# Seven block products in place of eight for gate and up of 20 hidden tiles, in an eight-core fp32 decoder trunk

### What is the reference?

```
def rms_norm(x, g):
    xf = x.astype(jnp.float32)
    y = xf * lax.rsqrt(jnp.mean(xf * xf, axis=-1, keepdims=True) + RMS_EPS)
    return (y * g.astype(jnp.float32)).astype(x.dtype)

def swiglu(h, w_in, w_out):
    u = h @ w_in
    gate, up = u[..., :D_FF], u[..., D_FF:]
    return (jax.nn.silu(gate) * up) @ w_out

h = h + 0.5 * swiglu(rms_norm(h, g_ffn1[0]), w_ffn1_in[0], w_ffn1_out[0])
```

### What does the change do?

For the last 20 of the 22 tiles gate and up are no longer computed by eight block products (two halves of the model width x gate and up x two halves of the tokens) but by seven, in Winograd's form. The operands of the products are sums and differences of blocks.

- **Weights.** The seven left operands are half units of 512 columns: three of them blocks as they are, four of them sums or differences that VectorE makes in place in the raw slot (`combine_weights`), each once the split of what it overwrites is done. ScalarE and VectorE split half units: seven of each per tile in place of two whole ones. The ring has the same size and turns by half units (`STEPS`, `FOLLOWS`, `RING_AT`).
- **Stream.** The seven right operands (`xs_hi`, `xs_lo`) are made once: three blocks and four combinations. They need more room, so that the raw slots are 7 during the first FFN; 6 more (`freed_raw`) come behind its last gate and up product.
- **Products.** TensorE makes product j with 4 x 3 matmuls of 264 columns into one bank. A product is added by TensorE onto a bank into which ScalarE has copied another one's result. Per tile: 7 x 12 = 84 matmuls, 4 copies by ScalarE (3 to PSUM, one to SBUF), two silus of half width, and on VectorE two half sums and two half products for the hidden tile.
- **Normalisation first.** Since `rinv` is no longer applied to results, the stream is normalised before it is split. TensorE waits for the squares and makes the column sums ahead of its first product (`WARM` is (0, 0): `keep_warm` issues nothing). The ones for the sums are written by GpSimd rather than fetched. All of `h` is fetched ahead of the weights.
- The first two tiles keep eight block products (`plain_products`), two units each as before, on the normalised stream.

The core of the diff:

```diff
-RAW = 13
+RAW = 7
+FREED = 6
+PLAIN = 2
+WARM = (0, 0)
+PRODUCTS = 7
...
             for k in range(DK):
                 sp.dma_start(h[:, k, :], xT[:, k, :]).then_inc(x_landed[k], 16)
-                if k in FIRST_UNITS:
-                    fetch(FIRST_UNITS.index(k))
-            sp.dma_start(consts[:, :], consts_d).then_inc(consts_landed, 16)
-            for u in range(len(FIRST_UNITS), UNITS):
+            for u in range(UNITS):
                 fetch(u)
+                if u == 4:
+                    sp.dma_start(consts[:, :], consts_d).then_inc(consts_landed, 16)
```

TensorE, a tile of seven products, and what it does ahead of the plain tiles:

```diff
+            def group(b, l, g):
...
+                for j in range(PRODUCTS):
+                    step = STEP[u, j]
+                    pe.wait_ge(lo_ready, step + 1)
+                    if j == 0:
+                        pe.wait_ge(hid_made, 2 * (f - 1))
...
+                    elif j == 2:
...
+                        pe.wait_ge(copied, 4 * g + 1)
+                    elif j == 4:
...
+                        pe.wait_ge(copied, 4 * g + 3)
+                    elif j == 6:
...
+                        pe.wait_ge(copied, 4 * g + 4)
+                    whi, wlo = ring_of(step)
+                    to = bank(n, (A_, Z_, B_, A_, B_, C_, D_)[j])
+                    for k in range(DK // 2):
+                        blk = slice(k * P, (k + 1) * P)
+                        for i, (w, a) in enumerate(((whi, xs_hi), (whi, xs_lo), (wlo, xs_hi))):
+                            mm = nc.tensor.matmul(to, w[:, blk], a[:, j, k, :], start=j < 2 and k == i == 0,
+                                                  stop=k == DK // 2 - 1 and i == 2, skip_group_check=True)
...
+            pe.wait_ge(square_added, DK)
+            column_sums(3)
+            keep_warm(WARM[1])
+            plain_products()
```

ScalarE, a tile:

```diff
+            def group(b, l, g):
...
+                before_result_of(u, 0)
+                act.wait_ge(*done(STEP[u, 0]))
...
+                nc.scalar.activation(bank(n, B_), bank(n, A_), ACT.Copy).then_inc(copied, 1)
+                if l > 0:
+                    hidden(f - 1)
+                act.wait_ge(*done(STEP[u, 1]))
...
+                nc.scalar.activation(gate_s[:, 0:HALF], bank(n, Z_), ACT.Copy).then_inc(copied, 1)
+                before_result_of(u, 1)
+                act.wait_ge(*done(STEP[u, 2]))
+                act.wait_ge(silu_ready, 2 * f)
+                nc.scalar.activation(bank(n, C_), bank(n, B_), ACT.Copy).then_inc(copied, 1)
+                before_result_of(u, 2)
+                before_result_of(u, 3)
+                act.wait_ge(*done(STEP[u, 3]))
+                act.wait_ge(hid_made, 2 * f)
+                nc.scalar.activation(silu_s[:, 0:HALF], bank(n, A_), ACT.Silu).then_inc(silu_ready, 1)
+                before_result_of(u, 4)
+                act.wait_ge(*done(STEP[u, 4]))
...
+                nc.scalar.activation(bank(n, D_), bank(n, B_), ACT.Copy).then_inc(copied, 1)
+                before_result_of(u, 5)
+                before_result_of(u, 6)
+                act.wait_ge(summed, 2 * g + 2)
+                nc.scalar.activation(silu_s[:, HALF:T], gate_s[:, HALF:T], ACT.Silu).then_inc(silu_ready, 1)
```

VectorE, the combinations of the weights, a tile, and the start:

```diff
+            def combine_weights(u, j):
...
+                dve.wait_ge(lo_ready, STEP[u, j] + 1)
+                if j == 0:
+                    dve.wait_ge(*landing(u + 1))
+                    nc.vector.tensor_tensor(a11, a11, a21, ALU.subtract).then_inc(w_combined, 1)
+                    dve.wait_ge(w_combined, 4 * g + 1)
+                    nc.vector.tensor_tensor(a21, a21, a22, ALU.add).then_inc(w_combined, 1)
+                elif j == 1:
+                    nc.vector.tensor_tensor(a21, a22, a11, ALU.subtract).then_inc(w_combined, 1)
+                else:
+                    dve.wait_ge(w_combined, 4 * g + 3)
+                    nc.vector.tensor_tensor(a12, a12, a21, ALU.subtract).then_inc(w_combined, 1)
...
+            def group(b, l, g):
...
+                before_result_of(u, 0)
+                if l > 0:
+                    hidden_rest(f - 1)
+                before_result_of(u, 4)
+                dve.wait_ge(*done(STEP[u, 4]))
...
+                dve.wait_ge(copied, 4 * g + 4)
+                nc.vector.tensor_tensor(up_s[:, HALF:T], bank(n, B_), gate_s[:, 0:HALF], ALU.add).then_inc(summed, 1)
+                before_result_of(u, 5)
+                dve.wait_ge(*done(STEP[u, 5]))
+                dve.wait_ge(silu_ready, 2 * f)
+                nc.vector.tensor_tensor(gate_s[:, HALF:T], bank(n, C_), gate_s[:, 0:HALF], ALU.add).then_inc(summed, 1)
+                before_result_of(u, 6)
...
+                nc.vector.tensor_tensor(hid_s[:, HALF:T], up_s[:, HALF:T], silu_s[:, HALF:T], ALU.mult).then_inc(hid_made, 1)
+                dve.wait_ge(*done(STEP[u, 6]))
+                nc.vector.tensor_tensor(hid_s[:, 0:HALF], bank(n, D_), silu_s[:, 0:HALF], ALU.mult).then_inc(hid_made, 1)
...
+            for k in range(DK):
+                if k + 1 < DK:
+                    normed(k + 1)
+                normed_low(k)
+                if k in (1, 3, 5):
+                    low_steps(2 + k // 2)
+            combine_x(1)
+            combine_x(4)
+            combine_x(2)
+            combined_low(1)
+            combined_low(2)
+            plain_hidden(0)
+            hidden_rest(0)
+            before_result_of(2)
+            combine_x(6)
+            combined_low(4)
+            combined_low(6)
+            before_result_of(3)
+            plain_hidden(1)
```

More of the change, by code:

```diff
@@ L82, with step_of, steps_before, low_count @@
 SPLIT = [u for u in range(POOL_AT) if not O_AT + O_SPLIT <= u < O_AT + DK]
-RANK = {u: i for i, u in enumerate(SPLIT)}
-def last_free(u):
-    return max(v for i, v in enumerate(SPLIT) if i < RING or SPLIT[i - RING] < u)
+STEPS = []
+for _u in SPLIT:
+    if _u in GATES:
+        STEPS += [(_u, _j) for _j in range(PRODUCTS)]
+    elif _u - 1 not in GATES:
+        STEPS.append((_u, None))
+STEP = {s: i for i, s in enumerate(STEPS)}
+RING_AT, FOLLOWS = [], []
+_place, _user = 0, {}
+for _i, (_u, _j) in enumerate(STEPS):
+    _n = 2 if _j is None else 1
+    if _n == 2:
+        _place += _place % 2
+    _at = _place % (2 * RING)
+    RING_AT.append(_at)
+    FOLLOWS.append(max(_user.get(_at + _e, -1) for _e in range(_n)))
+    for _e in range(_n):
+        _user[_at + _e] = _i
+    _place += _n
+def step_of(u, j=None):
+    if (u, j) in STEP:
+        return STEP[u, j]
+    return min(i for i, s in enumerate(STEPS) if s[0] >= u)
+def steps_before(step):
+    n = max(i for i, f in enumerate(FOLLOWS) if f < step) + 1
+    return n
+def low_count(u):
+    if u in GATES:
+        return STEP[u, 5] + 1
+    if u - 1 in GATES:
+        return STEP[u - 1, 6] + 1
+    return STEP[u, None] + 1 if (u, None) in STEP else None
+def drained_by(u):
+    return sum(1 for v in range(u + 1) if v >= 2 * PLAIN and v not in GATES and v - 1 not in GATES)
 COLS_A = D // 2
 PART = COLS_A // 2
-FIRST_UNITS = (0, 2, 5)
 BEHIND = 2
@@ L335, in mask_of, with done, ring_of, source_of @@
             return consts[0:Q, C_MASK + h * Q:C_MASK + (h + 1) * Q]
-        def first_units():
-            for b, nf in enumerate(BLOCKS):
-                for l in range(nf):
-                    yield b, l, BLOCK_AT[b] + 2 * l
+        def done(step):
+            u, j = STEPS[step]
+            if j is None or j == PRODUCTS - 1:
+                return unit_done, u + (1 if j is None else 2)
+            return product_done, (PRODUCTS - 1) * GATES.index(u) + j + 1
+        def ring_of(step):
+            at, half = RING_AT[step] % 2, UNIT // 2
+            cols = slice(0, UNIT) if STEPS[step][1] is None else slice(at * half, (at + 1) * half)
+            return w_hi[:, RING_AT[step] // 2, cols], w_lo[:, RING_AT[step] // 2, cols]
+        def source_of(step):
+            u, j = STEPS[step]
+            half = lambda v, e: raw_of(v)[:, e * (UNIT // 2):(e + 1) * (UNIT // 2)]
+            if j is None:
+                return raw_of(u)[:, 0:unit_cols(u)]
+            return (half(u, 0), half(u + 1, 0), half(u + 1, 0), half(u, 1), half(u, 0), half(u, 1), half(u + 1, 1))[j]
+        def landing(u):
+            return landed[SLOT[u]], 16 * (TAKEN[u] + 1)
+        def bank(l, i):
+            at = (5 * l + i) % 8
+            return psum[at // 2][:, at % 2, 0:HALF]
+        A_, Z_, B_, C_, D_ = range(5)
         FFNS = [(FFN_AT[0], G_FFN2, Q, 2), (FFN_AT[1], G_FFN1B, Q, 4)]
@@ new lines, in combined_high, with plain_silu, hidden @@
+            def combined_high(j):
+                act.wait_ge(x_combined, {1: 1, 2: 3, 4: 3, 6: 4}[j])
+                nc.scalar.activation(xs_hi[:, j, :, :], combination(j), ACT.Copy).then_inc(x_combined_hi, 1)
+            def plain_silu(f):
+                act.wait_ge(unit_done, 2 * f + 1)
+                if f > 0:
+                    act.wait_ge(hid_made, 2 * f)
+                nc.scalar.activation(two(silu_s[:, :]), pair(2 * f), ACT.Silu).then_inc(silu_ready, 2)
+            def hidden(f):
```

(31 more changed lines are left out.)

346 lines of the change are left out of this document (230 added, 116 removed).

### What does the profiler show before the change?

The page is one execution under the profiler, slowest core; times in us unless marked ns, Lnnn a source line. Parts: engine busy times, 40 slices in busy tenths (PEclk is TensorE's granted clock), DMA queues, the critical chain, the costliest instruction groups (busy, mean ns, idle before and its releaser), DMA issues.

```text
span 859.2 us, 13386 instructions; the slowest of 8 cores (854.9 to 859.2 us)
## 1 busy us (share of the span) xinstructions
PE 816.3 (95%) x5669; PEld 672.5 (78%) x5669; DVE 470.4 (55%) x571; ACT 360.0 (42%) x495; POOL 4.1 (0%) x12
## 2 busy tenths in 40 slices
PE   5999999999999999999999999999999999999765
PEld 4999999999999999999998888756665666642111
DVE  4754442344443344466536666759998999930001
ACT  5532221222221122244325444568888988821001
POOL 0000000000000000000000000000000000000000
PEclk9999999999999999999999999999999999999998
DMA  8943233233233213234136233699999999999995
GB/s 262 331 135 89 84 98 99 74 98 96 77 99 92 73 58 98 80 119 121 52 98 197 74 99 103 184 335 330 333 334 327 322 330 337 328 340 322 342 323 194
DMA packets 45306, 160.90 MB, mean 187 GB/s; under 512 B 5288, under 2 KB 5544, under 8 KB 45248
## 3 DMA queue, kind: packets, MB, share of 16 engines
q1 hardware_dynamic: 44800, 159.35, 58.0%
q0 software_dynamic: 288, 0.57, 0.3%
q10 hardware_dynamic: 160, 0.13, 0.0%
HBM read 159.77 MB, written 0.26 MB: 186 GB/s over the span
## 4 chain that ended last, share of the span: by engine, by line
PE 85%; DMA 10%; DVE 3%; ACT 1%; issue 1%; SPq 0%; DVEq 0%
PE pair L404 41%; PE pair L459 15%; PE pair L654 14%; PE pair L678 7%; DMA kv_raw<-weights 4%; DMA raw<-weights 3%; DMA more_raw<-weights 2%; PE pair L603 2%; PE pair L498 1%; PE pair L549 1%; PE pair L759 1%; PE pair L579 1%; PE pair L479 1%; PE pair L555 1%; DVE stats L1204 1%
## 5 line engine op out<-in xcount | busy, mean ns | idle before, releaser
L1054 DVE TENSOR_TENSOR w_lo<-raw,w_hi 128x1024 fp32r<-128x1024 f32 (+1 forms) x154 | 185.8, 1210 | 64.7 <-ACT w_hi L814 61.9
L404 PE MATMUL pair<-x_hi,w_hi 128*128 128x264 f32 x960 | 199.9, 289 | 14.7 <-DVE w_lo L1054 10.2
L814 ACT ACTIVATE w_hi<-raw 128x1024 fp32r<-128x1024 f32 (+1 forms) x154 | 160.5, 1043 | 105.4 <-PE pair L459 72.4
L404 PE MATMUL pair<-x_lo,w_hi 128*128 128x264 f32 x960 | 196.8, 287 | 0.0
L404 PE MATMUL pair<-x_hi,w_lo 128*128 128x264 f32 x960 | 195.8, 285 | 0.0
L404 PEld LDWEIGHTS pair<-x_hi,w_hi 128*128 128x128 f32 x960 | 150.3, 191 | 17.2 <-DVE w_lo L1054 11.6
L404 PEld LDWEIGHTS pair<-x_lo,w_hi 128*128 128x128 f32 x960 | 151.0, 190 | 0.0
L404 PEld LDWEIGHTS pair<-x_hi,w_lo 128*128 128x128 f32 x960 | 151.0, 191 | 0.0
L459 PE MATMUL pair<-hid_hi,w_hi 128*128 128x264 f32 x352 | 71.7, 285 | 0.0
L459 PE MATMUL pair<-hid_lo,w_hi 128*128 128x264 f32 x352 | 71.5, 285 | 0.0
L459 PE MATMUL pair<-hid_hi,w_lo 128*128 128x264 f32 x352 | 71.1, 283 | 0.0
(11 more groups left out here) (176 smaller groups left out, 850.1 us busy)
## 6 DMA issues: line engine op xcount, KB each, us to landing
raw<-weights SPq DMA_DIRECT2D x178, 512.0 KB, 11.1
kv_raw<-weights SPq DMA_DIRECT2D x59, 512.0 KB, 18.8
more_raw<-weights SPq DMA_DIRECT2D x55, 512.0 KB, 18.5
raw<-weights SPq DMA_DIRECT2D x8, 384.0 KB, 3.5
h<-xT SPq DMA_DIRECT2D x8, 264.0 KB, 9.5
consts<-constants SPq DMA_DIRECT2D x1, 752.0 KB, 11.2
scale_row<-pool_scale POOLq DMA_DIRECT2D x2, 128.0 KB, 7.1
final_row<-g_final POOLq DMA_DIRECT2D x2, 128.0 KB, 8.7
```

The lines of the kernel that those rows point to most:

```text
L404: mm = nc.tensor.matmul(psum[at][:, e, 0:HALF], w[:, blk], a[:, k, e * HALF:(e + 1) * HALF], start=(k == 0 and w is whi and a is x_hi), st ...
L814: nc.scalar.activation(w_hi[:, i % RING, 0:n], raw_of(v)[:, 0:n], ACT.Copy).then_inc(hi_ready, 1)
L1054: nc.vector.tensor_tensor(w_lo[:, i % RING, 0:n], raw_of(v)[:, 0:n], w_hi[:, i % RING, 0:n], ALU.subtract).then_inc(lo_ready, 1)
```

### How fast was the old version?

| what | value |
|---|---|
| median of three runs | 865.18 us |
| profiled execution | 861.02 us |
| span of its slowest core, first to last instruction | 859.2 us |
| spans of the eight cores | 854.9 to 859.2 us |
| TensorE matmul busy | 816.3 us, 95% |
| VectorE, ScalarE busy | 470.4 us (55%), 360.0 us (42%) |
| DMA | 160.90 MB, mean 187 GB/s |

### Did it help?

Run time went down by 1.4%.

The kernel after the change takes 853.60 us in the median of four runs (853.16 to 854.17), beside 865.12 us before (864.42 to 867.75). The ratio is 0.9862, with a 95% interval of 0.9840 to 0.9883: faster by 11.5 us, between 10 and 14. Forecast were 853.5 us and 11.7 us.

What follows compares the result with a forecast made beforehand. TensorE was taken to bound the kernel to about 560 us, the weight stream after. Saved 27.4 us in 19 tiles less 15.7 lost at the start gives 11.7: 865.2 to 853.5 us, range 847.5 to 863.

Steps and rivals of the forecast that it cites:

- The bound: Whole kernel: TensorE sets the pace to about 560 us, then the weight stream; first-FFN savings move the end one for one.
- The gain on TensorE: First-FFN tiles: 84 matmuls in place of 96 at 0.1216 us, 10.22 us per tile, 1.46 us less.
- Rival (4): First-FFN tiles: spacing in one bank rises to 0.132 us, 11.1 us per tile, 869 us; chance 0.05.
- VectorE's turn: VectorE's work per first-FFN tile, summed by start distances: 10.24 us, which tiles then take, saving 1.44 us each.
- The tight wait and its slack: In each tile, product 6 waits for ScalarE's fourth copy; about 2 us of slack, filled again during each block's output units.
- The start: Up to tile 2 done: first product at 24 us, tile done at 66.2 against 50.45, a loss of 15.7 us.
- The sum: Whole kernel: 27.4 us saved over 19 tiles, 15.7 lost at the beginning, 11.7 us less.
- I keep that distance: Profiled time 861.02 stands 4.2 us below the median; the same offset was assumed after, 849.3 profiled and 853.5 median.
- VectorE busy over 95%: Sign to look for in the eight tiles of block 1: VectorE busy more than 95% of the time.
- (1): First-FFN tiles: no overlap between VectorE's instructions, 10.7 us per tile, 860 us; chance 0.15.
- (2): First-FFN tiles: every VectorE instruction starts 0.10 us behind its forerunner's end, 12.2 us per tile, 888 us; chance 0.10.
- (3): Before tile 2 is done: cheaper beginning, bounded by TensorE, loss 10.5 us, 848.3 us; chance 0.15.

Runs made afterwards that it cites:

- the warmed kernel: Changed kernel with TensorE multiplying unread ones, 11 times ahead of the column sums and 7 between them and its first product; 854.49 us, ratio to before 0.9914.

### Why was the prediction right, and where its steps were off?

**The bound.** Held. TensorE's progress through the first FFN reaches the end: the 12 matmuls more per tile cost 27.8 us at the mark of block 2 and 27.8 at the end. Of the gain over before about 1 us is missing at the end (means of the cores: 12.7 at the mark of the later FFN, 11.5 and 11.9 in the span). This is a comparison with a single trace of before; what takes that 1 us isn't shown. The saturated stretch begins about 10 us sooner (12 were forecast): in windows of 5 us the DMA share is 0.94 from 540 on, where before has 0.44 at 545 and 1.01 from 550 on.

**The gain on TensorE.** Held: 10.21 us per tile (forecast 10.22), 0.1215 per matmul with twelve in one bank. Rival (4), a spacing of 0.132, isn't there.

**VectorE's turn.** The step's price for an instruction that waits for VectorE's own last result was off: taken as 0.10 behind the end from one pair in the earlier trace rows, it is 0.03 to 0.04 behind in the low halves and combinations of 512 columns. Four such places give -0.25 us, small terms the other way +0.07; the turn is 10.06, not 10.24. As this lies below TensorE's 10.21, TensorE is the bound of the tiles and not VectorE. On the time this did little, 19 x 0.03 = 0.6 us, since the step had put the turn so close to TensorE's.

**The tight wait and its slack.** Held in place: with VectorE too long by 0.89 us, product 6 waits for the fourth copy. The slack was taken as 2 us, which is right in size: 1.6 us in block 1 of the kernel with three subtractions more, and 2.7 in the kernel that waits for each result (eight turns of 11.45 are 91.6, its tiles took 258.48 - 122.81 - 46.73 = 88.9). But it is given anew by each block's output units, and the rivals were charged it once, so their 860 and 888 were some us too high.

**The start.** 15.0 us for 15.7. First product 23.87 (24), column sums over at 17.1 (17.5) after 2.10 us (2), stream normalised 36.1 (36.1), plain tiles over at 52.6 (51.5), tile 2 at 65.4 (66.2). The forecast's last steps, by which copies queue behind ScalarE's combined stream, were 0.8 too long. The first output unit was named at 118 to 119 and came at 116.68: that number disagreed with the prediction's own terms, since 66.2 + 5 x 10.24 is 117.4.

**The sum.** 27.4 - 15.7 = 11.7 forecast; measured are 27.9 (19 x 1.47) and 15.0, which is 12.9, and the marks give 12.8 at block 2 (353.01 against 365.79). The medians give 11.5, 12.3 and 11.7 us on the occasions when both kernels ran side by side. The gain was forecast 1.2 us too small up to that mark, and the 1 us that is missing behind it was not forecast. That these two cancel, and 853.5 lies 0.1 us beside the median, is luck.

**The profiled execution.** The step that failed is "I keep that distance". The forecast for the profiled execution was 849.3, and it took 853.33, 4 us more. The 4.2 us by which the first trace of before lies under the median are not a property of the kernel or of profiling: it has the short saturated stretch (289.6 us, 331 GB/s) of the other chips, the trace of after the long one (295.4 us, 325 GB/s) of the first. It did no harm to the forecast of the median, because the distance was added again. But whoever compares the two profiles alone finds 7.7 us and looks for 4 lost ones that were never there.

**VectorE busy over 95%** was wrong as a sign to look for: 69.84 of 81.60 us are busy in block 1, 86%. Starts overlap the end of the forerunner, 0.70 per turn is idle in front of low 2, and only 119 of the 8 x 16 = 128 instructions start in that window, as some of the first tile were done during the output units. It is full only by its start distances.

**The rivals.** (1), no overlap, is refuted by the 0.60 distances of 0.69 us instructions. (2) doesn't occur by itself, but its mechanism exists: put in by hand, it makes the change slower than before, by 1.3%. Its price was 12.2 us per turn and is 11.45, mainly because of 0.10 for 0.03. (3), a start bounded by TensorE, is refuted by the warmed kernel: TensorE is 1.9 us sooner at tile 2 and waits 0.85 of them away at the first copy.

Open stays what decides between 0.03 and 0.10 behind an own result. The kernel that waits for each result gives a hint: where the wait for the same result stands twice in its program, ahead of a combination, the start is 0.09 and 0.11 behind the end (193.90 + 0.69 and 194.68, 196.88 + 0.69 and 197.68), elsewhere 0.03 to 0.04; but after itself has two waits ahead of its first combination and 0.03. Open stays, too, why one chip streams 1 to 2% slower than two others, and on which chip the first trace of before was taken.

### What carries over to other kernels?

Where a saving on the bounding engine is paid with work on a helper, sum the helper's start distances through one turn, waits included, and compare with the new, shorter turn: here 10.06 against 10.21 us gave the whole gain, and 1.04 us more would have taken it all. Work that moves ahead of the first product costs its whole serial chain; measure that loss by itself (the saving undone, the rest kept), and shorten the chain at its longest links: the reciprocal and cold column sums gave 3.5 us back. And when the end is set by a saturated stream, compare marks ahead of it, or medians of the same chip, but not the spans of two single traces of which nobody knows whether one chip made both.

### What was not expected of the hardware?

- The overlap of VectorE's instructions: 0.08 us before the end of the forerunner without a wait, 0.03 behind it with a wait for its result, so that a wait costs 0.12 to 0.13 us each (0.60 to 0.73, 0.34 to 0.47) even where the result is a moment away.
- A GpSimd operation of 1056 columns beside VectorE made VectorE's one take 3.45 us in place of 1.26.
- The reciprocal of 528 columns takes 3.45 us on VectorE, Exp of the same 0.64 on ScalarE, behind a Ln of 0.70 that stands where the root stood.
- The stream at saturation, with all eight cores at work, moved 324 to 327 GB/s per core on one chip and 329 to 331 on two others (means of the eight cores between 620 and 780 us), whatever the kernel; the stretch behind the later FFN's mark took 294 to 296 us on the first and 289 to 292 on the others.
